# Moving the window-attention score unit from the middle step of a job to its last step

### Which function is being tuned?

```python
def sink_attention(q, k, v, bias, mask, sink):          # mixer A: window of 128, 8 heads
    s = einsum(q, k) * HEAD_DIM ** -0.5 + bias
    s = where(mask, s, -inf)
    m = maximum(max(s), sink)
    p = exp(s - m)
    return einsum(p / (sum(p) + exp(sink - m)), v)

def dsa_attend(q, qi, wi, k_all, v_all, ki_all, t_pos, topk, rel_bias):   # mixer B: 8 heads
    score = sum over 4 indexer heads of relu(qi . ki) * wi
    idx = top_k(score, 256)                              # the keys that each query attends to
    s = einsum(q, k_all[idx]) * HEAD_DIM ** -0.5 + bias
    return einsum(softmax(s), v_all[idx])

out = x + concat(oa * silu(ga), ob * silu(gb)) @ w_out
```

### Which lines change?

The A unit of jobs 0 and 1 is placed in the last step of the job two before it, instead of the step with index `n_steps // 2`. Where that job has one or two steps the two are the same step, so tiles 1 to 8 keep their order and tiles 9 to 31 change. In the last step the A unit comes ahead of the B unit or units of that step. All counts of the semaphores follow from `PLACED`.

```diff
@@ -1192,7 +1192,7 @@
         for _j in range(len(score_units(_n))):
             PLACED[_from, min(_j, n_steps(_from) - 1)].append(("score", _n, _j))
     elif _t:
-        PLACED[_n - 2, n_steps(_n - 2) // 2].append(("score", _n, 0))
+        PLACED[_n - 2, n_steps(_n - 2) - 1].append(("score", _n, 0))
     if _k == 2:
         PLACED[_n, n_steps(_n) - 1].append(("gate", _t, 0))
     if _k == 0 and _t:
```

### Where does the old version spend its time?

The page is one execution under the profiler, slowest core; times in us unless marked ns, Lnnn a source line. Parts: engine busy times, 40 slices in busy tenths (PEclk is TensorE's granted clock), DMA queues, the critical chain, the costliest instruction groups (busy, mean ns, idle before and its releaser), DMA issues. The chain is left out here.

```text
span 5344.3 us, 73770 instructions
## 1 busy us (share of the span) xinstructions
PE 4322.6 (81%) x24457; PEld 2751.6 (51%) x24457; DVE 3627.3 (68%) x6737; ACT 3250.8 (61%) x6235; POOL 1731.5 (32%) x1384
## 2 busy tenths in 40 slices
PE   6777777776678778673048999999999999989999
PEld 3443443443334334341036777777777777764444
DVE  1457778889779889798947776676666666635111
ACT  1689788898789779787035665666566655530100
POOL 1444566765666775764022111110100000000000
PEclk8888888887889889886569999999999999999999
DMA  5111111001001011110072211111010100033432
GB/s 135 53 46 40 37 36 38 31 34 35 30 35 51 32 36 36 39 36 24 16 146 72 68 45 57 42 43 41 27 46 28 41 27 29 27 109 116 125 99 99
DMA packets 210852, 280.99 MB, mean 53 GB/s; under 512 B 51200, under 2 KB 139232, under 8 KB 210464
## 3 DMA queue, kind: packets, MB, share of 16 engines
q1 hardware_dynamic: 207520, 276.10, 17.3%
q10 hardware_dynamic: 2960, 0.17, 0.0%
HBM read 165.15 MB, written 112.10 MB: 52 GB/s over the span
## 5 line engine op out<-in xcount | busy, mean ns | idle before, releaser
L1009 DVE TENSOR_SCALAR_CACHE_REDUCE ties<-score,cand 128x512 int8<-128x512 f32 (+14 forms) x480 | 1253.9, 2612 | 141.8 <-POOL score L885 125.4
L568 PE MATMUL bank<-w,x 128*128 128x512 f32 (+1 forms) x2848 | 1243.8, 592 | 23.5 <-DVE w L907 12.9
L777 ACT ACTIVATE act_junk<-score,a_cand,a_sign 128x384 int8<-128x384 f32 (+14 forms) x450 | 990.9, 2202 | 15.0
L1700 DVE CUSTOM_DVE_ANT_0 row<-bank,mask 128x512 f32<-128x512 f32 (+3 forms) x1024 | 622.8, 639 | 386.3 <-PE bank L1500 385.9
L568 PEld LDWEIGHTS bank<-w,x 128*128 128x128 f32 x2848 | 571.1, 204 | 604.1 <-issue 535.9
L1627 ACT ACTIVATE pT<-bank 128x512 f32<-128x512 f32 (+2 forms) x704 | 371.1, 527 | 743.4 <-PE bank L1516 742.3
L584 PE MATMUL bank<-kiT,qi 128*128 128x512 f32 (+3 forms) x1136 | 396.9, 493 | 430.1 <-ACT relu L707 226.5
L1500 PE MATMUL bank<-kT,q_part 128*128 128x512 f32 (+3 forms) x2304 | 652.0, 405 | 6.1 <-DVE part L1700 3.7
L1606 ACT ACTIVATE row<-row,top 128x1024 f32<-128x1024 f32 (+7 forms) x640 | 634.0, 992 | 5.0 <-DVE top L1713 4.9
L1516 PE MATMUL bank<-ident,row 128*128 128x128 f32 x4224 | 574.2, 274 | 32.6 <-DVE pT L1759 25.9
L1545 PE MATMUL bank<-pT,v 128*64 128x128 f32 x8448 | 589.5, 280 | 0.0
(11 more groups left out here) (215 smaller groups left out, 4735.5 us busy)
## 6 DMA issues: line engine op xcount, KB each, us to landing
qk_t<-ring SPq DMA_DIRECT2D x66, 256.0 KB, 2.0
gates<-ring SPq DMA_DIRECT2D x66, 256.0 KB, 2.0
gate<-gates SPq DMA_DIRECT2D x33, 512.0 KB, 3.5
out<-x_in SPq DMA_DIRECT2D x33, 512.0 KB, 2.9
x<-in_x_prompt SPq DMA_DIRECT2D x32, 512.0 KB, 3.7
q_raw<-qk_t SPq DMA_DIRECT2D x64, 256.0 KB, 5.8
mixed<-mixT SPq DMA_DIRECT2D x64, 256.0 KB, 2.1
mix_in<-mixed SPq DMA_DIRECT2D x32, 512.0 KB, 4.3
```

Of the source, the lines that this page charges most:

```text
L568: ins = pe.matmul(p_bank[n % 2][:, 0:n1 - n0], held[:, c * P:(c + 1) * P], w[:, c, n0:n1], start=(c == 0), stop=(c == KC - 1))
L777: tick(act.activation(junk, row, ACT.Sign, bias=c, scale=back, accum_out=a_sum[:, :]))
L1009: n = tick(dve.tensor_scalar(ties[:, 0:width], row, c.bitcast(F32), 0.0, ALU.is_ge, ALU.add, accum_out=counts[:, i:i + 1]))
L1700: ins = dve.tensor_tensor_reduce(row[k % 2][:, h, c0:c0 + w0], s[:, h * STEP + c0 - c:h * STEP + c0 - c + w0], more, 1.0, PAD, ALU.add, AL ...
```

### How fast was the old version?

| | |
|---|---|
| time, median of 3 (lowest to highest) | 5352.73 us (5346.08 to 5353.97) |
| time of the profiled execution | 5346.08 us |
| its span | 5344.3 us |
| TensorE (PE) busy | 4322.6 us, 81% of the span |
| VectorE (DVE) busy | 3627.3 us, 68% |
| ScalarE (ACT) busy | 3250.8 us, 61% |
| GpSimd (POOL) busy | 1731.5 us, 32% |

### What was expected?

TensorE was taken to set the end in the attention over the prompt. Waits rising from 2.4 to 4.3 us a tile over 23 tiles add 43.7 us, about 5396 us; predicted 5395 us, range 5373 to 5418 us.

### Did it help?

Change in run time: +1.3%.

| | before | after |
|---|---|---|
| time, median | 5350.12 us | 5420.36 us (5418.57 to 5422.72) |
| span of the profiled execution | 5344.3 us | 5420.7 us |

The ratio is 1.0132, 95% interval 1.0114 to 1.0149: slower by 70.2 us, or 1.3%. The time lies above the top of the predicted range (5418 us), and the added time is 1.6 times the forecast 43.7 us.

What follows compares the result with a forecast made beforehand.

Steps and rivals of the forecast that it cites:

- Direction and place: Attention over the prompt, tiles 9 to 31: slower, chance 0.88, with nothing behind this stage giving the loss back.
- The term for the waits: Job entries of tiles 9 to 31: TensorE's waits rise from 2.4 to 4.3 us a tile, 43.7 us in sum.
- the waits are the whole price: Tiles 9 to 31: TensorE at full granted clock, no instruction added or removed, only 43.7 us of waits added.
- The strongest way to the other side: At wide tiles' entries, existing waits (0.94 us) swallow longer ones: 5345 to 5352 us; chance of the same 0.08.
- The size of a middle stall: In a job's middle step the A unit makes the next head-1 copy late by only 0.28 us.

### Why was the prediction wrong in its size?

The prediction said that the moved work would make TensorE wait longer for VectorE's copy, by 43.7 us over tiles 9 to 31, that this was the whole cost, and that the kernel would take 5395 us, 5373 to 5418 us. It took 5420.4 us against 5350.1 us before.

**The main cause.** The change moves the score unit of the window attention (the A unit) to the last step of a job. There its roughly 2.9 us on VectorE stand ahead of the B unit's near parts, the maximum, the gate scaling and the copy of head 1's transposes for the next job. TensorE runs out of other work there and stands still for about 2 us, twice a tile, in 18 of the 23 tiles. That costs twice: once as waiting (56.0 us of listed waits became 96.3 us) and once more because the granted clock falls from full speed to 1.2 GHz for some microseconds after most of these waits (the same matmuls took 1660.5 us instead of 1623.4 us). With both waits filled by 432 useless transposes the clock stayed at 1.00 and the kernel took 5395.4 us against 5345.8 us before, so what is left without the clock's fall is 49.7 us. With 0.93 us less on VectorE for each moved unit (a maximum over 32 instead of 256 columns) the long waits were as much shorter on average, the stretch's clock was 1.00 and the kernel took 5350.9 us against 5345.8 us.

**Direction and place: right.** TensorE sets the end in this stretch (97% busy before), and nothing later gave the loss back: the last stage began 76.1 us later in the profile and ended 76.4 us later.

**The term for the waits: right.** The entries of tiles 5 to 8, which had the new layout already, waited 4.3 us a tile, the later ones 2.4 us; 23 x 1.9 = 43.7 us was forecast and 40.3 us measured. The sum per tile held although the late tiles are wider: the wait arises at a job's edge, and the long waits of the changed kernel are 2.1 and 2.0 us at tile 9's entry and 1.9 and 1.8 us at tile 31's.

**The step that failed: "the waits are the whole price".** The prediction took matmul time as fixed and wrote that TensorE ran at full granted clock from 2981 to 4700 us. That was true of the layout that was to go. For the layout that was to come, the same four tiles that gave the 4.3 us also had the price of the clock in the trace of the kernel before. Its windows view over 2900 to 2980 us, the entries of tiles 7 and 8, and its timeline behind tile 7's wait into job 0 read:

```profile
2900.00:2980.00 80.00, 69.76 (x613) 52.64 (x611) 57.42 (x186) 49.35 (x132) 15.03 (x6) 0.98 0.23 70
...
2937.80:2942.20 4.40, 4.40 (x33) 3.12 (x32) 1.59 (x6) 3.60 (x11) 0.00 (x0) 0.61 0.68 199
```

```profile
2937.45 0.44 PE L1516 MATMUL bank<-ident,row_a 128*128 128x128 f32 x2 [1.79 <-DVE pT L1759]
...
2938.41 1.10 PE L1516 MATMUL bank<-ident,row_a 128*128 128x128 f32 x4
```

The clock was 0.61 for 4.4 us behind a wait of 1.79 us, and four transposes took 1.10 us where 0.66 us is their time elsewhere. So a term that the sum put at nothing was missing, and the profile of the changed kernel puts it at 37.1 us of longer matmuls. With the 40.3 us of waits it makes up the stretch's 76.2 us to within some 1 us. The net price of the clock is smaller, since with slow matmuls 13.2 us of waits for ScalarE's copy do not come up: with the long waits filled the clock stayed at 1.00, and the change cost 46.2 us in the stretch and 49.7 us by the times, near the 43.7 us forecast. The clock's fall adds the remaining 30.0 us in the stretch and 20.5 us by the times.

The Trainium skill, in "TensorE: Matmul & The Clock Gate", section "HAM oscillation — how this bites in real kernels", tells of a kernel in which each wait for data throws TensorE back to the low clock, so that the next piece of work starts slow every time. This trace agrees in kind and not in every case: 26 of 36 long waits were followed by a clock below 0.9, 10 were not.

**The strongest way to the other side: it did not come about.** The prediction feared that the new wait would swallow the wait for ScalarE's copy that was already at the entry, and that the middle stalls saved would balance the rest. The waits for ScalarE's copy did fall, from 26.5 to 11.1 us, but the slow clock took them and not the new wait: in the three tiles with a long wait into job 0 and no fall of the clock they were 0.82 to 0.94 us as before, and with the long waits filled and the clock at 1.00 they were back at 24.3 us. The middle stalls saved were part of the 29.5 us of waits for VectorE's copy, and these waits grew to 75.8 us all the same, by 46.3 us.

**The size of a middle stall: too small.** A middle stall was put at 0.28 us, which is tile 31's; in narrower tiles a middle unit makes waits of up to 1.21 us (tile 9), and tile 31's own costs 0.51 us from the start of its transposes to the matmuls behind them. With the units in the middle and the shorter maximum, the kernel took 5319.9 us against 5348.5 us before, 28.6 us less for 46 units, or 0.62 us a unit. This did not spoil the sum, because the sum compared whole tiles and not single stalls.

What stays open: why one wait of 2 us is followed by the low clock and the next, as long, is not (10 of 36). No run placed the A unit in the last step behind the B units, so how much of the loss lies in its place ahead of them is not shown.

### What carries over to other kernels?

On the engine that sets the end, a wait has two prices: its length and the clock behind it. When one part of a trace already has the layout that is planned for the rest, take both from there, the idle time before its instructions and the duration of the same instructions after it. A lump of work on a partly idle engine belongs where the busy engine has whole steps in hand, ahead of them and not at a seam where its next input hangs on the end of that queue: even with the shorter maximum, and with the clock at 1.00 in both layouts, the 46 units cost 34.4 us more at the seam than in the middle. The Trainium skill, in "Perfetto Trace Analysis", section "Optimizing Scalar/DVE Operations", says of ScalarE and VectorE that where they are not saturated and still cause bubbles on other engines, breaking up their instructions may let work be completed sooner. No run here broke one up. That such an engine's time counts is shown: 0.93 us less in each of 46 units, on an engine with a third of its time free, was worth 65.1 us to the changed layout (70.2 us above its kernel before became 5.1 us).

### What did the runs show of the hardware?

- Waits of 1.7 to 2.5 us in a stretch that was otherwise at full clock were followed by a granted clock below 0.9 in 26 of 36 cases, 109 us at 1.2 GHz together or 4.2 us for each; with waits near 1 us it was 1 of 36, and with the waits filled by identity transposes the stretch's mean was 1.00.
- A stall in the middle of a group of transposes cost 0.51 us where 0.28 us of idle time was listed.
- Slow matmuls are partly free where another engine would have held TensorE up next: beside 37.1 us more busy time, 13.2 us of waits for ScalarE's copy were gone.
- Extra work on the critical engine made the changed kernel faster: 432 transposes in the waits, 20.5 us less.
